# A hybrid decoder layer: the first RMS norm applied after the input projection, and x kept turned for the residual

## What was changed

- The raw x is turned and split, without the norm. The weight g_mix is loaded as 8 rows, turned by PE into a column for each block of channels, and VectorE multiplies it into each raw chunk of w_in before ScalarE makes its high part.
- The inverse root of each token is made once for all nine tiles, written to DRAM and read back into every partition (`rms1`). VectorE multiplies it into u, q, k, v after ScalarE has taken them out of PSUM, and into the gates as it takes them out of PSUM itself; the sigmoid then runs in place in `gate_st`.
- VectorE adds high and low parts of turned x together again (`x_rows`), they are stored to DRAM, and the output projection loads them into two `xT` buffers; the turns of x and their copies in that stage are gone.
- Gate chunks are cut at 416 columns to 1,088 in all, before at 418 to 1,092.

The diff, cut to its core (`...` is left out):

```diff
 THIRDS = [(0, NP), (NP, NP), (2 * NP, T - 2 * NP)]
-GATE_CUTS = [(0, 418), (418, 418), (836, TP - 836)]
+GATE_CUTS = [(0, 416), (416, 416), (832, T - 832)]
...
@@ -556,14 +563,12 @@
             def load_x(j):
                 sp.dma_start(xtok[0:TILE_ROWS[j], j, :], x_tiles[j]).then_inc(x_in[j], 16)
 
+            sp.dma_start(gmix_rows[0:KD, :], g_mix[0].rearrange("(k p) -> k p", p=P)).then_inc(gmix_in, 16)
             load_x(0)
+            load_chunk(0, 0, in_views(0), wait=False)
             load_x(1)
-            sp.dma_start(gmix_b[:, :], g_mix.partition_broadcast(P).rearrange("p a d -> p (a d)")).then_inc(gmix_in, 16)
-            load_x(2)
-            load_chunk(0, 0, in_views(0), wait=False)
-            load_x(3)
             load_chunk(1, 1, in_views(1), wait=False)
-            for j in range(4, NTILE):
+            for j in range(2, NTILE):
                 load_x(j)
 
...
@@ -589,8 +594,30 @@
             sp.dma_start(k_sample[0][:, 0:WIN - DEC_T], cache_k[0][:, DEC_T:WIN]).then_inc(dram_copy, 16)
             sp.dma_start(v_sample[0][:, 0:WIN - DEC_T], cache_v[0][:, DEC_T:WIN]).then_inc(dram_copy, 16)
 
+            def spread_rms1():
+
+                sp.wait_ge(root1_ready, 1)
+                with nc.allow_non_contiguous_dma(reason="one inverse root for each token"):
+                    sp.dma_start(rms1_dram[0, 0:SEQ].rearrange("(j p) -> p j", p=P), rstd[:, 0:NTILE - 1])\
+                        .then_inc(rms1_stored, 16)
+                    sp.dma_start(rms1_dram[0, SEQ:T].rearrange("(j p) -> p j", p=NSAMP), rstd[0:NSAMP, NTILE - 1:NTILE])\
+                        .then_inc(rms1_stored, 16)
+                sp.wait_ge(rms1_stored, 32)
+                sp.dma_start(rms1[:, 0:T], rms1_dram.partition_broadcast(P).rearrange("p a t -> p (a t)"))\
+                    .then_inc(rms1_in, 16)
+
+            def store_x(m):
+
+                sp.wait_ge(x_sum, m + 1)
+                sp.dma_start(x_dram[m], xsum[m % 2][:, 0:T]).then_inc(x_spilled[m % 2], 16)
+
             for c in range(2, CHUNK_GATE):
                 load_chunk(c, c % 2, in_views(c))
+                if c == 3:
+                    spread_rms1()
+                if 3 <= c < 7:
+                    store_x(2 * (c - 3))
+                    store_x(2 * (c - 3) + 1)
             for cg in range(4):
                 if cg == 0:
 
...
@@ -615,7 +642,7 @@
 
             def store_gate(cg, half):
 
-                sp.wait_ge(proj_done, cg + (FILL_GATE + 1))
+                sp.wait_ge(gate_done, cg + 1)
                 sp.dma_start(gates_dram[cg], gate_st[:, half, :]).then_inc(gate_out[half], 16)
 
             with sp.Fori(0, 6) as n:
...
@@ -640,14 +667,12 @@
             sp.wait_ge(gate_out[1], 16 * 8)
             load_gates(1, 1)
 
-            def load_xcol(m, half):
-                c = bass.ds(m * P, P)
-                sp.dma_start(xcol[half][:, 0:NTILE - 1, :], x_p.rearrange("(j p) d -> p j d", p=P)[:, :, c])\
-                    .then_inc(xcol_in[half], 16)
-                sp.dma_start(xcol[half][0:NSAMP, NTILE - 1, :], x_s[:, c]).then_inc(xcol_in[half], 16)
-
-            load_xcol(0, 0)
-            load_xcol(1, 1)
+            def load_xT(m):
+                sp.dma_start(xT[m % 2][:, 0:T], x_dram[m]).then_inc(xT_in[m % 2], 16)
+
+            sp.wait_ge(x_spilled[0], 16 * KH)
+            sp.wait_ge(x_spilled[1], 16 * KH)
+            load_xT(0)
             for m in range(KD):
                 if m < KD - 2:
...
@@ -676,6 +699,12 @@
                 if m == 5:
                     sp.wait_ge(w_lo, CHUNK_OUT + 8)
                     load_gate(0)
+                if m < KD - 2:
+
+                    sp.wait_ge(y_spilled, 16 * m + 16)
+                    sp.wait_ge(yg_done, m + 1)
+                    sp.wait_ge(sq_done, m + 1)
+                    load_xT(m + 2)
 
             def store_act(j):
 
...
@@ -845,7 +874,7 @@
             def turn_tokens(j):
 
                 rows = TILE_ROWS[j]
-                pe.wait_ge(x_scaled, j + 1)
+                pe.wait_ge(x_in[j], 16)
                 if j in X_FREED:
 
                     pe.wait_ge(x_lo, X_FREED[j])
@@ -855,6 +884,8 @@
                 ins.then_inc(xt_full, 1)
 
             pe.wait_ge(const_done, 1)
+            pe.wait_ge(gmix_in, 16)
+            pe.transpose(PS[:, 3, 0:KD], gmix_rows[0:KD, :], ident[0:KD, 0:KD]).then_inc(g_turned, 1)
             turn_tokens(0)
             turn_tokens(1)
             pe.wait_ge(w_lo, 1)
...
@@ -1131,28 +1162,15 @@
                 branch(i * 2 + 3, 1)
 
 
-            def project(m, half, first, second, ready=None, read=None):
+            def project(m, half, ready=None, read=None):
                 pe.wait_ge(w_lo, m + (CHUNK_OUT + 1))
                 pe.wait_ge(acc_free, m + (FILL_OUT - 1) - FILL_BRANCH)
-
-                def turn_x():
-                    pe.wait_ge(xcol_in[half], (m - half) * 16 + 32)
-                    for j in range(NTILE - 2):
-                        ins = pe.transpose(aux[:, j * P:(j + 1) * P], xcol[half][:, j, :], ident[:, :])
-                    return ins
-
-                def turn_x_last():
-                    pe.transpose(aux[:, 0:P], xcol[half][:, NTILE - 2, :], ident[:, :])
-                    return pe.transpose(aux[:, P:P + NSAMP], xcol[half][0:NSAMP, NTILE - 1, :], ident[0:NSAMP, 0:NSAMP])
-
-                gemm(half, CHUNK_OUT + half, 0, range(KD), mx_hi, mx_lo,
-                     {first: lambda: aux_round(m * 2 + AUX_X, turn_x),
-                      second: lambda: aux_round(m * 2 + (AUX_X + 1), turn_x_last)}, ready, read)
-
-            project(0, 0, 12, 18, ready=lambda k: pe.wait_ge(mix_lo_done, k + 1))
+                gemm(half, CHUNK_OUT + half, 0, range(KD), mx_hi, mx_lo, None, ready, read)
+
+            project(0, 0, ready=lambda k: pe.wait_ge(mix_lo_done, k + 1))
             for m in range(1, KD - 1):
-                project(m, m % 2, 9, 18)
-            project(KD - 1, (KD - 1) % 2, 3, 14, read=mx_read)
+                project(m, m % 2)
+            project(KD - 1, (KD - 1) % 2, read=mx_read)
 
             def token_squares():
 
...
@@ -1401,9 +1419,12 @@
             def copy(dst, src):
                 return act.activation(dst, src, ACT.Copy)
 
-            def split_hi(half, pair):
-
-                act.wait_ge(raw_in[half], landed(pair))
+            def split_hi(half, pair, scaled_too=False):
+
+                if scaled_too:
+                    act.wait_ge(w_scaled, pair + (half + 1))
+                else:
+                    act.wait_ge(raw_in[half], landed(pair))
                 copy(up_hi[:, half], raw[:, half]).then_inc(w_hi, 1)
 
             def x_split(j):
@@ -1424,38 +1445,33 @@
                     act.activation(sq_junk[0:rows, :], xtok[0:rows, j, :], ACT.Square, accum_out=ssq[0:rows, j:j + 1])\
                         .then_inc(x_sq, 1)
 
-            def x_roots(g):
-                tiles = slice(*X_GROUPS[g])
-                act.wait_ge(x_ms, g + 1)
-                act.activation(root[:, tiles], ssq[:, tiles], ACT.Sqrt).then_inc(x_root, 1)
+            def x_roots():
+                act.wait_ge(x_ms, 1)
+                act.activation(root[:, :], ssq[:, :], ACT.Sqrt).then_inc(x_root, 1)
 
 
             act.activation(smx[:, 0:1], ones[:, 0:1], ACT.Sqrt)
+            x_split(0)
+            split_hi(0, 0, True)
+            x_split(1)
+            split_hi(1, 0, True)
             x_squares(0)
-            x_roots(0)
             x_squares(1)
-            x_roots(1)
+            x_split(2)
             x_squares(2)
-            split_hi(0, 0)
-            x_split(0)
-            x_split(1)
+            x_split(3)
             x_squares(3)
-            split_hi(1, 0)
-            x_roots(2)
+            x_split(4)
             x_squares(4)
+            x_split(5)
+            x_split(6)
             x_squares(5)
             x_squares(6)
-            x_roots(3)
+            x_split(7)
             x_squares(7)
-            x_split(2)
-            x_split(3)
+            x_split(8)
             x_squares(8)
-            x_roots(4)
-            x_split(4)
-            x_split(5)
-            x_split(6)
-            x_split(7)
-            x_split(8)
+            x_roots()
 
             for f, (kind, n) in enumerate(ENTRIES):
                 act.wait_ge(acc_full, f + 1)
...
@@ -1499,15 +1515,9 @@
                     else:
                         for k in range(4):
                             branch_input(k)
-                    act.wait_ge(acc_full, n * 2 + (FILL_GATE + kv + 1))
-                    if not first:
-
-                        act.wait_ge(gate_out[kv], n * 16)
-                    act.activation(gate_st[:, kv, 0:2 * 418].rearrange("p (a n) -> p a n", a=2),
-                                   PS[:, 3 * kv:3 * kv + 2, 0:418], ACT.Sigmoid)
-                    act.activation(gate_st[:, kv, 2 * 418:TP], PS[:, 3 * kv + 2, 0:TP - 2 * 418], ACT.Sigmoid)\
-                        .then_inc(proj_done, 1)
```

(210 more changed lines are left out.)

16 lines of the change are left out of this document (6 added, 10 removed).

## The computation

```python
def rmsnorm(x, g):
    inv = lax.rsqrt(jnp.mean(x * x, axis=-1, keepdims=True) + EPS)
    return (x * inv) * g

def layer(x, ...):
    h = rmsnorm(x, g_mix)
    z = h @ w_in                       # 1024 -> 4*128 (u) + 4*128 (q) + 128 (k) + 128 (v) + 2048 (gates)
    u, q, k, v, gl = jnp.split(z, SPLITS, axis=-1)
    a = pool_mix(u, pool_prefix, pos0, w_pool_grp, pool_scale)
    o, k_state, v_state = attend(q, k, v, sinks)
    ga, gb = jnp.split(jax.nn.sigmoid(gl), N_BRANCHES, axis=-1)
    mixed = ga * (a @ w_branch_pool) + gb * (o @ w_branch_attn)
    x = x + mixed @ w_out
    f, conv_state = conv_ffn(x, conv_prefix, g_ffn, w_up, conv_w, conv_b, w_down)
    return x + f, ...
# then rmsnorm(x, g_final)
```

## Where the time went without the edit

| | before |
|---|---|
| median of 3 runs | 1360.92 us (1360.44 to 1361.6) |
| profiled execution: its time, its span | 1362.12 us, 1360.3 us |
| PE busy | 1335.0 us (98%), 8771 instructions |
| weight loads of PE (PEld) | 1254.0 us (92%) |
| VectorE (DVE) busy | 856.9 us (63%) |
| ScalarE (ACT) busy | 583.5 us (43%) |
| GpSimd (POOL) busy | 112.1 us (8%) |
| granted clock of PE | 0.999 |
| chain that ended last | PE 96%, DVE 3%, DMA 1% |
| moved by DMA | 151.15 MB, mean 111 GB/s |

### One profiled run, no edit

How to read it: one execution, slowest core, us unless ns; L and a number is a source line. 1 busy time by engine, 2 the same in 40 slices (tenths; PEclk the granted TensorE clock), 3 DMA queues, 4 the chain that set the end, 5 groups by cost and what they waited for, 6 DMA issues and landing times.

```text
span 1360.3 us, 22000 instructions
## 1 busy us (share of the span) xinstructions
PE 1335.0 (98%) x8771; PEld 1254.0 (92%) x8771; DVE 856.9 (63%) x1155; ACT 583.5 (43%) x989; POOL 112.1 (8%) x287
## 2 busy tenths in 40 slices
PE   6999999999999999998999999999999999999997
PEld 5999988999999999998999999999999988877886
DVE  6324555544556553468888888888888863555554
ACT  6212344454452113454544544545455554454442
POOL 1000100000000001211011110111111200000000
PEclk9999999999999999999999999999999999999999
DMA  9221012212126434322132231322312486557562
GB/s 289 54 47 52 21 55 76 79 64 80 64 91 195 125 108 128 115 93 66 49 96 64 80 96 48 96 73 71 95 55 89 156 283 208 175 193 241 180 209 88
DMA packets 155675, 151.15 MB, mean 111 GB/s; under 512 B 21714, under 2 KB 136358, under 8 KB 155565
## 3 DMA queue, kind: packets, MB, share of 16 engines
q1 hardware_dynamic: 155589, 149.95, 34.9%
HBM read 118.79 MB, written 32.34 MB: 111 GB/s over the span
## 4 chain that ended last, share of the span: by engine, by line
PE 96%; DVE 3%; DMA 1%; ACT 0%; issue 0%; SPq 0%; DVEq 0%
PE PS L820 35%; PE PS L1198 33%; PE PS L1281 18%; PE PS L841 2%; PE PS L984 1%; PE PS L1009 1%; PE PS L994 1%; PE PS L1297 1%; PE PS L1294 1%; PE PS L853 1%; PE PS L1330 1%; PE PS L959 1%; DMA gmix_b<-in_g_mix_dram 1%; PE PS L1141 0%; DVE a_lo L2099 0%
## 5 line engine op out<-in xcount | busy, mean ns | idle before, releaser
L1281 PE MATMUL PS<-dw_hi,da 128*128 128x512 f32 x704 | 219.6, 393 | 0.0
L1281 PEld LDWEIGHTS PS<-dw_hi,da 128*128 128x128 f32 x704 | 131.3, 188 | 30.0 <-DVE ytok L2389 0.4
L2324 DVE TENSOR_TENSOR dw_lo<-dw_raw,dw_hi 128x1024 fp32r<-128x1024 f32 x66 | 80.8, 1225 | 120.3 <-ACT da L1402 120.2
L1198 PE MATMUL PS<-y_lo,s_hi 128*128 128x272 f32 x528 | 151.6, 287 | 0.0
L1281 PE MATMUL PS<-dw_lo,da 128*128 128x512 f32 x352 | 137.7, 391 | 0.0
L820 PE MATMUL PS<-h_hi,up_hi 128*128 128x418 f32 (+3 forms) x576 | 130.9, 335 | 0.0
L1402 ACT ACTIVATE dw_hi<-dw_raw 128x1024 fp32r<-128x1024 f32 x66 | 70.0, 1060 | 137.5 <-DMA da_raw<-act_scratch 137.5
L820 PE MATMUL PS<-h_hi,up_lo 128*128 128x418 f32 (+3 forms) x576 | 128.6, 331 | 0.0
L820 PE MATMUL PS<-h_lo,up_hi 128*128 128x418 f32 (+3 forms) x576 | 127.5, 329 | 0.0
L1835 DVE TENSOR_TENSOR up_lo<-raw,up_hi 128x1024 fp32r<-128x1024 f32 x42 | 60.5, 1441 | 99.3 <-ACT up_hi L1402 99.3
L1198 PE MATMUL PS<-yb_hi,a_hi 128*128 128x272 f32 x352 | 101.3, 288 | 2.0 <-DVE a_lo L2099 1.3
(11 more groups left out here) (299 smaller groups left out, 3095.8 us busy)
## 6 DMA issues: line engine op xcount, KB each, us to landing
dw_raw<-in_w_down_dram SPq DMA_DIRECT2D x66, 512.0 KB, 3.5
raw<-in_w_up_dram SPq DMA_DIRECT2D x44, 512.0 KB, 4.0
raw<-in_w_in_dram SPq DMA_DIRECT2D x22, 512.0 KB
act_scratch<-conv_val SPq DMA_DIRECT2D x22, 512.0 KB, 4.7
gates_scratch<-gate_st SPq DMA_DIRECT2D x16, 546.0 KB, 2.8
gates<-gates_scratch SPq DMA_DIRECT2D x16, 546.0 KB, 4.4
da_raw<-act_scratch SPq DMA_DIRECT2D x44, 192.0 KB, 3.9
y_scratch<-xT SPq DMA_DIRECT2D x8, 544.0 KB, 2.7
```

Source lines behind the costliest of these rows:

```text
L1198: ins = pe.matmul(PS[:, bank, 0:HALF], w[:, k, :], f(q % 2, k), start=start and k == 0 and t == 0, stop=k == KH - 1 and t == 2, skip_group ...
L1281: ins = pe.matmul(PS[:, banks_of(j)[h], :], x, r[:, w], start=(s % NFF == 0 and t == 0), stop=(s % NFF == NFF - 1 and t == 2))
L2324: dve.tensor_tensor(dw_lo[n][:, :], dw_raw[n][:, :], dw_hi[n][:, :].bitcast(F32), ALU.subtract)
```

## A guess before measuring

TensorE, busy 98% of the span, was taken to set the time. Terms 8.2 + 4.0 + 0.7 - 0.7 = 12.2 us took 1360.9 to 1348.7 us; range 1344.5 to 1353.0 us, 8 times in 10.

## Timing with the edit

The edit saved 0.64% of the run time.

| | before | after |
|---|---|---|
| median | 1360.68 us (1360.05 to 1361.6, 4 runs) | 1352.81 us (1350.58 to 1353.07, 4 runs) |
| ratio | | 0.9936, 95% interval 0.9925 to 0.9948 |
| profiled execution: its time, its span | 1362.12 us, 1360.3 us | 1350.58 us, 1348.8 us |

The change made the kernel 0.64% faster, 7.9 us by the medians. One thing has to be known to read these numbers: executions of the changed kernel fall in two groups some 3 us apart, and the trace after is one of the lower group.

The account below looks back on a forecast made before the run.

Parts of the forecast that it names:

- The start gives 4 us: Start of the kernel: first product at 13 us in place of 17.00 us, as raw x is turned as it lands.
- 72 turns at 0.13 us, less the last chunk: 8.2 us: Projection into the residual: 72 transposes removed save about 9.4 us, less about 1.2 us lost where VectorE paces the last chunk.
- Four columns less are 0.7 us: Gates: 4 columns less in each of 24 rounds of 16 chunks save 0.7 us.
- The third chunk's low part comes 0.7 us late: First projections: passes adding up turned x stand ahead of the third weight chunk's split, costing 0.7 us.
- Nothing is lost from the gates on: Gates: VectorE's added 2.5 us a gate mostly fits under ScalarE's exponentials, with 3.6 us of slack, so no loss.

## Afterwards

### Why the time came out so

**The main cause of the gain.** The kernel's time is TensorE's (98% busy), and the gain comes from the output projection, where the change took the turns of x, their copies and the single buffer behind them out. With this part alone put into the kernel before, a load of as many bytes in place of the turns, the projection took 97.2 us in place of 106.4 us and the kernel 1351.57 us in place of 1361.49 us. That is as fast as the whole change: the other part, the norm applied after the input projection, gains about as much as it costs.

Its gains are read from the traces, as no run took them alone. Raw x turned as it lands, with the weight chunk loaded third, brought the first product from 17.00 to 12.90 us, and the gates became 2.0 us shorter. Its costs are 2.9 us of waiting where the gates begin, 1.0 us where the branches begin, and the clock. The 13 executions of the changed kernel lie in two groups, eight at 1352.8 to 1353.9 us and five at 1349.9 to 1350.7 us, with medians 2.7 us apart. In the traced one of the eight TensorE's clock fell behind the first of these waits, and in two traced ones of the five it did not. That it fell in the other seven is taken from their mean granted clock, 0.996, against 0.997 to 0.998 in the five. The 11.5 us between the two traces are 7.9 us between the medians because the execution traced before lies 1.4 us above its median and the one traced after 2.2 us below its own.

**"The start gives 4 us": the mechanism right, the size helped by the trace it was read from.** The forecast counted the order of the loads and the VectorE passes ahead of the first product, and put that product at 13 us; it began at 12.90 us. But 17.00 us before was a late execution: four traces with the old start begin at 15.75 to 17.00 us, seven with the new one at 12.66 to 13.08 us, by the means 3.5 us apart, of which 3.2 us are left at the last pooling product.

**"72 turns at 0.13 us, less the last chunk: 8.2 us": the mechanism right, the size 1.0 us short.** It came to 9.2 us. A chunk shrank by 1.32 us on the average of six, from 13.27 to 11.95 us, where nine turns at 0.13 us are 1.17 us: a hook costs TensorE more than its turns, as the three products behind one take 0.77 us and others 0.66 us. The last chunk gave nothing, as forecast: 13.23 us before, 13.22 us after, with VectorE at 19.90 of 20 us in both. A kernel with 56 of the 72 turns left out gained only 3.0 us: the turns that remained had to wait for ScalarE's copies, 0.49 us in the chunk looked at, and four of seven chunks took 13.0 to 13.1 us by a ring of copy, turn, products, addition and low part through the single buffer. Before, this ring had only 0.2 us of slack in the same chunk. So the gain of 9.2 us is not that of the turns alone but of the turns together with the copies and the second buffer, of which the forecast spoke only in that the load needs no TensorE.

**"Four columns less are 0.7 us": short.** A gate takes 15.05 us in place of 15.19 us, 2.1 us over 16 gates. Moving the cuts to 416 columns without dropping any gave 15.15 us a gate, 0.5 us in all; the rest is not explained.

**"The third chunk's low part comes 0.7 us late": did not happen.** TensorE did not wait for it. It waited 0.6 us at 22.3 us for the low part of turned x, which was in no term.

**"Nothing is lost from the gates on": the step that failed.** Inside the repeated gates it held: the slack of 3.6 us ahead of the turned probabilities took the added scalings of VectorE, and no gate waits. But it was measured in a gate in the middle and carried to the passage into the first gate, where there is no slack. There VectorE scaled a weight chunk (1.20 us), then normed k (1.27 us), GpSimd copied k (1.41 us, before 0.40 us), and TensorE stood 2.87 us, where before it did not stand at all. With the norm of k put first and split, the wait shrank to 1.1 us, but TensorE got the turned probabilities hardly earlier (13.7 us behind the start of the last pooling product, 13.9 us in the changed kernel and 11.0 us before), because the score maximum stood in VectorE's order behind the low part of that chunk, at 158.79 us in place of 158.85 us. With that moved behind the softmax as well, the wait came back as 2.98 us in front of the sample scores. So what costs the 2.9 us is not one wait but VectorE's and ScalarE's ordered work around the first two softmaxes; an order that is free of it was not found. At the other end of the gates, the last gate's results now pass VectorE ahead of the branches' low parts, and TensorE waits for these (0.53 us at 412.3 us and shorter gaps ahead of it, 1.0 us in all); the residual's part alone does not show it (95.6 us from branches to projection as before, 96.6 us with the whole change). No run moved this work away, so the cause is read from the trace and not tested.

GpSimd's copy of k is slow when VectorE works on two operands from SBUF beside it: 1.41 us with the low part of a chunk running from 155.98 us, 0.40 us in the trace before with VectorE idle. The Trainium skill, "SBUF — State Buffer", section "Who interferes with whom", states that a VectorE instruction with two inputs in SBUF contends with a GpSimd instruction that reads SBUF; by that rule, the traces agree.

**The clock was in no term of the forecast.** In one execution of the changed kernel the windows show the granted clock at 1.00 up to 157.2 us. TensorE stood for 2.87 us up to 157.7 us, and from 157.2 us the clock was half for 6.8 us; the rest of that trace lies 3.0 us later than that of an execution with the same wait and full clock. With 20 turns of the identity put into the wait, which make nothing shorter, the clock stayed full there in the trace and none of five executions was in the group above 1352.8 us; with the wait cut to 1.1 us none of five was either. With a long wait at 165.1 to 168.1 us instead, the fall moved with it, to 167.1 us. That the wait brings the fall is shown by these, as far as ten executions without against 8 of 13 with it can show it; why it comes in some executions and not in others with the same wait is not. The Trainium skill, "TensorE: Matmul & The Clock Gate", section "What's actually happening", has a gate ahead of the array that lets through a share of the clock's pulses by how busy the array has lately been; the moved fall agrees with it.

**The range held narrowly, and with luck.** The forecast was 1348.7 us and the median is 1352.8 us, 0.2 us inside the upper end of 1344.5 to 1353.0 us. The errors partly cancel: 1.0 and 1.4 us too little for turns and columns and 0.7 us for a delay that did not come, against 2.9 and 1.0 us of waits not seen, 0.5 to 0.8 us too much for the start, and some 3 us of clock in most executions. Without the last, the five quick executions lie at 1350.3 us.

### What to carry to other kernels

Slack measured in a steady loop says nothing on the passage into it: before moving work onto an engine off the critical path, read that engine's order at each handover between stages, and count what stands in it ahead of what TensorE needs next. A wait of TensorE of some 3 us can cost twice, here 2.9 us as a wait and 3.0 us as half clock behind it. To price work hooked into a stream of products, take out the whole hook, its copies and waits with it, and look in the trace for the ring that takes over the pace when only a part is gone. When a change has two parts, measure each alone: here one of them brought the whole gain. And read a forecast's landmark in more than one execution where the start is set by loads: this one varied by 1.25 us.

### What the runs showed of the hardware

- A fall of the clock follows a wait of 2.87 us in some executions and not in others: granted 0.50 for 6.8 us in one trace, for 3.4 us behind a wait of 2.14 us in another, full clock behind 2.87 us in two traces. Products took nearly twice as long meanwhile (the scores 2.08 us, else 1.13 us).
- A fall behind 613 us for 3.4 us, where VectorE paces, cost nothing that the landmarks show: of two traces of the changed kernel with full clock at the wait for k, one has it and one has not, and both turn the inverse roots at 622.7 us and span 1348.9 and 1348.8 us.
- GpSimd's copy of 128x256 float32 took 0.40 us beside an idle VectorE and 1.26 to 1.41 us beside one with two SBUF operands. VectorE's low part of a weight chunk, from two SBUF operands, took 1.22 us at 13 us in the trace before and 2.76 us at 533.9 us, beside GpSimd's addition of squares.
